# Own rows by indirect transfer, memory turned in x's place, restaged weight splits, in a two-layer encoder on 8 cores

**Trace summary.** How to read it: one execution, slowest core, us unless ns; L and a number is a source line. 1 busy time by engine, 2 the same in 40 slices (tenths; PEclk the granted TensorE clock), 3 DMA queues, 4 the chain that set the end, 5 groups by cost and what they waited for, 6 DMA issues and landing times. The chain is left out here.

```text
span 1068.2 us, 16189 instructions; the slowest of 8 cores (1063.4 to 1068.2 us)
## 1 busy us (share of the span) xinstructions
PE 1020.5 (96%) x5972; PEld 867.8 (81%) x5972; DVE 606.9 (57%) x1178; ACT 476.7 (45%) x909; POOL 325.1 (30%) x170
## 2 busy tenths in 40 slices
PE   7999999998999999999999999999999988999997
PEld 7898999878888788888888888888888788877664
DVE  4546656674546667663156531642573667878672
ACT  3246756766455353222122321223454755655541
POOL 0543232113343224534444444443216103000000
PEclk9999999999999999999999999999999999999999
DMA  7421121212332123333323233233355115768981
GB/s 233 139 80 40 41 60 40 80 40 60 99 118 80 40 79 99 97 101 99 98 79 107 92 99 98 99 99 99 115 175 165 40 41 179 234 185 282 328 268 61
DMA packets 33915, 122.09 MB, mean 114 GB/s; under 512 B 3760, under 2 KB 3888, under 8 KB 33712
## 3 DMA queue, kind: packets, MB, share of 16 engines
q1 hardware_dynamic: 31968, 114.83, 34.1%
q10 hardware_dynamic: 1872, 6.24, 2.0%
HBM read 120.53 MB, written 0.52 MB: 113 GB/s over the span
## 5 line engine op out<-in xcount | busy, mean ns | idle before, releaser
L850 POOL TENSOR_TENSOR w_lo<-w_landed_tile,w_hi 128x1024 fp32r<-128x1024 f32 x113 | 273.6, 2424 | 446.9 <-ACT w_hi L853 400.6
L1104 PE MATMUL ps<-w_hi,x_turned 128*128 128x256 f32 (+1 forms) x1152 | 262.7, 312 | 8.5 <-DVE x_turned L1708 5.6
L1104 PE MATMUL ps<-x_turned,w_hi 128*128 128x512 f32 (+1 forms) x784 | 240.5, 388 | 0.3 <-DVE x_turned L1708 0.3
L853 ACT CAST w_hi<-w_landed_tile 128x1024 fp32r<-128x1024 f32 x132 | 138.4, 1049 | 185.6 <-PE ps L1104 180.7
L1104 PEld LDWEIGHTS ps<-w_hi,x_turned 128*128 128x128 f32 x1152 | 193.3, 193 | 18.3 <-issue 10.7
L1104 PE MATMUL ps<-w_lo,x_turned 128*128 128x256 f32 (+1 forms) x576 | 174.8, 304 | 0.0
L1104 PEld LDWEIGHTS ps<-x_turned,w_hi 128*128 128x128 f32 x784 | 145.6, 188 | 30.0 <-DVE x_turned L1708 0.7
L1104 PE MATMUL ps<-w_hi,regions 128*128 128x512 f32 (+1 forms) x532 | 159.5, 378 | 1.0 <-DVE regions L1708 0.7
L1104 PE MATMUL ps<-x_turned,w_lo 128*128 128x512 f32 (+1 forms) x392 | 151.8, 387 | 0.0
L1104 PEld LDWEIGHTS ps<-w_lo,x_turned 128*128 128x128 f32 x576 | 111.4, 193 | 3.1 <-issue 0.2
L1104 PEld LDWEIGHTS ps<-w_hi,regions 128*128 128x128 f32 x532 | 97.9, 188 | 19.3 <-ACT regions L853 0.9
(11 more groups left out here) (167 smaller groups left out, 1391.7 us busy)
## 6 DMA issues: line engine op xcount, KB each, us to landing
w_landed_tile<-weights_dram SPq DMA_DIRECT2D x154, 512.0 KB, 3.6
x_residual<-weights_dram SPq DMA_DIRECT2D x40, 512.0 KB, 6.1
scratch<-weights_dram SPq DMA_DIRECT2D x8, 512.0 KB, 8.3
probs<-weights_dram SPq DMA_DIRECT2D x6, 512.0 KB, 7.7
masks_conv_pick<-weights_dram SPq DMA_DIRECT2D x4, 512.0 KB, 5.7
attention_out<-weights_dram SPq DMA_DIRECT2D x4, 512.0 KB, 9.0
masks_conv_pick<-later_dram ACTq DMA_DIRECT2D x1, 1560.0 KB, 7.6
x_residual<-x_in_dram SPq DMA_DIRECT2D x4, 256.0 KB, 8.8
```

The lines of the kernel that those rows point to most:

```text
L850: ins = eng.tensor_tensor(lo, src, hi.bitcast(F32), ALU.subtract)
L853: ins = eng.copy(hi, src) if plan.engines[i][0] == "act" else eng.tensor_copy(hi, src)
L1104: ins = pe.matmul(dst, lhsT, rhs, start=start, stop=stop, skip_group_check=True)
```

**Timings so far.**

| | us |
|---|---|
| median of 3 runs | 1069.63 |
| the profiled execution's own time | 1070.31 |
| its span, slowest core (all cores 1063.4 to 1068.2) | 1068.2 |
| TensorE matmul busy | 1020.5 (96%) |
| VectorE busy | 606.9 (57%) |
| ScalarE busy | 476.7 (45%) |
| GpSimd busy | 325.1 (30%) |

**Task.**

```python
def trunk(x, mem, ...):
    for l in range(2):
        x = x + token_mixer(rms_norm(x, g_mix[l]), ...)        # window attention A (8 heads) + dilated attention B (8 heads)
        x = x + cross_attention(rms_norm(x, g_cross[l]), mem, ...)  # 4 heads, keys and values from rms_norm(mem) @ w_ckv
        x = x + conv_ffn(rms_norm(x, g_ffn[l]), ...)           # D_FF 2816, conv of width 3 over tokens on the gate
    return rms_norm(x, g_final)
```

**Modification.** The own rows: x is copied to DRAM, two halves of the columns, as layer 1's squares read it, and the own rows come back by two indirect transfers. The picking product and its matrix go. The memory of layer 1 is fetched before layer 0's last down product, squared and scaled inside its first half, and turned during layer 1's second chunk into the place that x had (`MEM_TURNED`). Turns of blocks go two at a time but for `mix`. The landing ring grows in two steps (2 and 3 slots), the first at layer 1's first tiles. Splits for the five more slots are placed at STAGED items inside the attention and not after it. WARM loses fillers.

```diff
-    ("turn", 1, "qk", "B0", 1, 1): (3, NEXT), ("qkv", 1, "B1", 1, 0, 1): (9, 3), ("turn", 1, "mem", 0, 0): (6, NEXT),
-    ("turn", 1, "mem", 1, 0): (6, NEXT), ("memv", 1, 0, 0): (8, NEXT), ("turn", 1, "probs", "B1", 3): (4, NEXT),
-    ("turn", 1, "heads", "B1", 0): (5, NEXT), ("turn", 1, "out", 4): (14, NEXT), ("score", 1, "X", 0): (8, NEXT),
+    ("turn", 1, "qk", "B0", 1, 1): (3, NEXT), ("qkv", 1, "B1", 1, 0, 1): (9, 3), ("turn", 1, "probs", "B1", 3): (4, NEXT),
+    ("turn", 1, "heads", "B1", 0): (3, NEXT), ("turn", 1, "out", 4): (4, NEXT), ("score", 1, "X", 0): (2, NEXT),
...
+STAGED = (("take", 1, "B1", 0),) + (("normalise", 1, "B1", 0),) * 3 + (("rstd", 1, "ob"),) * 3
...
-    return [("turn", l, what, k) for k in range(k0, k1, (2 if what == "ox" else 4) if l else 1)]
+    return [("turn", l, what, k) for k in range(k0, k1, blocks_turned(what) if l else 1)]
+def blocks_turned(what):
+    return 4 if what == "mix" else 2
...
+        memory = flat(memory_turned(1)[:-4])
+        if g == len(GROUPS) - 1:
+            items += memory[:2]
...
+            if (g, c) == (len(GROUPS) - 1, 0):
+                items += down[:size // 2] + memory[2:] + down[size // 2:]
...
-    items += [("rstd", l, "mix_all"), ("masks", l), ("sinks", l)] + flat(chunk[0][8:])
-    memory = memory_turned(l)
-    items += [("pick", l, 0), ("pick", l, 1)] + flat(memory[:2])
-    items += flat(chunk[1][:8]) + squares(l, "mix") + flat(chunk[1][8:10]) + [("rstd", l, "mix")] + flat(chunk[1][10:])
-    items += turns(l, "mix", 0, KD) + flat(interleave(chunk[2], memory[2:-4]))
+    memory = memory_turned(l)[-4:]
+    items += [("ownrows", l, 0), ("ownrows", l, 1), ("rstd", l, "mix_all"), ("masks", l), ("sinks", l)]
+    items += flat(chunk[0][8:]) + flat(chunk[1][:2]) + flat(interleave(chunk[1][2:12], memory)) + squares(l, "mix") + flat(chunk[1][12:])
+    items += turns(l, "mix", 0, KD) + flat(chunk[2][:4]) + [("rstd", l, "mix")] + flat(chunk[2][4:])
...
-    items += weave(steps[:4], fill[20:]) + weave(steps[4:5], memory[-4:-3]) + weave(steps[5:6], memory[-3:-1])
-    items += weave(steps[6:7], memory[-1:] + values[:4] + [squares_of(l, "oa"), [("rstd", l, "oa")]])
-    items += weave(steps[7:], values[4:KD] + [turns(l, "out", 0, 4)] + values[KD:] + lin_items(l, "outa", 0) + lin_items(l, "outa", 1))
+    items += weave(steps[:5], fill[20:]) + weave(steps[5:7], values[:KD] + [squares_of(l, "oa"), [("rstd", l, "oa")]])
+    items += weave(steps[7:9], [turns(l, "out", 0, 4)] + values[KD:])
+    items += weave(steps[9:], lin_items(l, "outa", 0) + lin_items(l, "outa", 1))
...
-    items += [("q1", l, 2, k) for k in range(4, KD)] + [("rawq", l, 2)] + flat(keys[12:]) + [("turn", l, "q1", 2)]
+    items += [("q1", l, 2, k) for k in range(4, KD)] + [("rawq", l, 2)] + flat(keys[12:13]) + [("turn", l, "q1", 2)]
+    items += flat(keys[13:])
...
-        whole_at = [MASKS[:, 2 * SEQ:2 * SEQ + TILE], SCR[:, 0:TILE], SCR[:, TILE:2 * TILE], AO[:, 3 * TILE:4 * TILE],
-                    PR[:, 0:2, :].rearrange("p a c -> p (a c)"), PR[:, 2:4, :].rearrange("p a c -> p (a c)")]
+        more_landing = [AO[:, 3 * TILE:4 * TILE], MASKS[:, 2 * SEQ:2 * SEQ + TILE]]
+        more_landing += [XT_WHOLE[:, n * TILE:(n + 1) * TILE] for n in (1, 2, 3)]
+        whole_at = [SCR[:, 0:TILE], SCR[:, TILE:2 * TILE]] + [X[:, t, :] for t in range(NT)]
...
+                elif it[0] == "ownrows":
+                    c = it[2]
+                    pool.wait_ge(rows_landed, 16)
+                    pool.wait_ge(x_copied[c], 16 * NT)
+                    pool.indirect_dma_start(XQ[:, c * 512:c * 512 + 512], None, x_copy[c][:, :],
+                                            bass.IndirectOffsetOnAxis(ROWS[:, 0:1], 0)).then_inc(own_landed[c], 16)
...
-                elif kind == "pick":
-                    c = it[2]
-                    dense_free(it)
-                    pe.wait_ge(later_landed, 16)
-                    for t in range(NT):
-                        ins = mm(PS[:, dense_bank(it), :], PICK[:, t, :], X[:, t, c * 512:c * 512 + 512],
-                                 t == 0, t == NT - 1)
-                    ins.then_inc(acc_ready, 1)
...
+                    if what == "mix_all":
+                        act.dma_start(x_copy[c][t * P:(t + 1) * P, :], src).then_inc(x_copied[c], 16)
```

More of the change, by code:

```diff
@@ L57 @@
 W_MORE, WHOLE_SLOTS = 5, 6
+IN_MORE_L1, IN_MORE_LATE = 2, 3
 DENSE_BANKS = 3
@@ L68 @@
 FIRST_COLS = P + GAIN_COLS + DEPTH * HA + NT + 1
-LATER_COLS = MASK_COLS + DEPTH * 4 * NF + NT * P
+LATER_COLS = MASK_COLS + DEPTH * 4 * NF
 R_A, R_B0, R_XK, R_W, R_COLS = 0, 6144, 10240, 2048, 12288
@@ L293, in first_layer @@
         made = max(made, upto)
+        memory = flat(memory_turned(1)[:-4])
+        if g == len(GROUPS) - 1:
+            items += memory[:2]
         for c in range(2):
             down = [("down", l, g, c, j) for j in range(size // 2)] + [("add", l, f"down{g}", c, t) for t in range(NT)]
-            if (g, c) != (len(GROUPS) - 1, 1):
+            if (g, c) == (len(GROUPS) - 1, 0):
+                items += down[:size // 2] + memory[2:] + down[size // 2:]
+            elif c == 0 or g < len(GROUPS) - 1:
                 items += down
@@ L459, in on_tensor_engine @@
         return it[2] == "X" or it[3] % 2 == 0
-    return it[0] in ("turn", "values", "value", "pick") or tile_of(it) is not None
+    return it[0] in ("turn", "values", "value") or tile_of(it) is not None
 def sums_of(it):
@@ L469, in sums_of @@
         return ("rawq",) + it[1:3]
-    if kind == "pick":
-        return it
     if kind == "lin" and it[5] == 0:
@@ L481, in down_bank, with places_in_ring @@
     return 0 if (what, c) == (f"down{len(GROUPS) - 1}", 1) else DOWN_BANK
[L484 to L495, removed]
+def places_in_ring(n, slots, growths):
+    order, held, size, out = list(range(slots)), {}, slots, []
+    for i in range(n):
+        for grow, more in growths:
+            if i == grow:
+                order = list(range(size, size + more)) + order
+                size += more
+        slot = order.pop(0)
+        order.append(slot)
+        out.append((slot, held.get(slot)))
+        held[slot] = i
+    return out
 def direct(tile):
@@ L533 @@
 }
+STAGED = (("take", 1, "B1", 0),) + (("normalise", 1, "B1", 0),) * 3 + (("rstd", 1, "ob"),) * 3
 class Plan:
     def before_split(self, i):
-        s = before_in_ring(self.split_index[i], W_SLOTS, W_MORE, self.grow_w)
+        s = self.w_places[self.split_index[i]][1]
         return None if s is None else self.split_tiles[s]
@@ L547, in before_landing @@
             return self.whole_tiles[n] if n >= 0 else None
-        s = before_in_ring(self.split_index[i], IN_SLOTS, IN_SLOTS, self.grow_in)
+        s = self.in_places[self.split_index[i]][1]
         return None if s is None else self.split_tiles[s]
@@ L564, in __init__ @@
         self.whole_index = {i: s for s, i in enumerate(self.whole_tiles)}
-        self.grow_in = next(self.tile_index[tile_of(it)] for it in items if it[:4] == ("qkv", 1, "B0", 2)) + IN_SLOTS
+        self.first_l1 = next(self.tile_index[tile_of(it)] for it in items if it[:4] == ("qkv", 1, "A", 2))
+        last_rotated = next(self.tile_index[tile_of(it)] for it in items if it == ("qkv", 1, "B1", 2, KD - 1, 1))
+        late = last_rotated + 1 + IN_SLOTS + IN_MORE_L1
+        self.in_places = places_in_ring(len(self.split_tiles), IN_SLOTS,
+                                        [(self.first_l1, IN_MORE_L1), (late, IN_MORE_LATE)])
         attended = items[:items.index(("values", 1, "B1", 0))]
         self.grow_w = sum(ends_tile(it) for it in attended) + W_SLOTS
+        self.w_places = places_in_ring(len(self.split_tiles), W_SLOTS, [(self.grow_w, W_MORE)])
         chunk_first = {}
@@ L577, in __init__ @@
             if last is None:
-                last = "attention done" if s >= W_SLOTS else "start"
-            elif i >= self.grow_w + W_MORE:
+                last = "start"
+            if 0 <= s - self.grow_w < len(STAGED):
+                last = STAGED[s - self.grow_w]
+            elif i >= self.grow_w + len(STAGED):
                 last = max(last, i - SPLIT_AHEAD)
@@ L588, in __init__ @@
         ended = told = 0
+        held, done = [], set()
         for it in items:
+            done.add(it)
             if it in WARM:
@@ L596, in __init__ @@
             if told < ended and on_tensor_engine(it):
-                self.items += after.get(told, [])
-                told += 1
-            if it == ("values", 1, "B1", 0):
-                self.items += after["attention done"]
+                now = after.get(told, [])
+                if now and STAGED[-1] not in done and now[0][2] > self.grow_w:
+                    held += now
+                else:
+                    self.items += now
+                told += 1
+            if it in STAGED:
+                self.items += after[it]
+            if it == STAGED[-1]:
+                self.items += held
+                held = []
```

(72 more changed lines are left out.)

**Effect.** Change in run time: +1.4%.

The changed kernel is slower: the two comparable executions took 1083.42 and 1085.00 us, against 1069.23 to 1070.13 us before, a ratio of 1.0135 with a 95% interval of [1.0111, 1.0160]. (Three more executions, at 1169.83, 1178.15 and 1186.06 us, had the cores of one die at a mean granted clock of 0.81 to 0.88 and are left out of this ratio, as such executions of the kernel before are.)

What follows compares the result with a forecast made beforehand. TensorE was taken to bound the kernel, busy 206.68 of 225 us between 735 and 960 us. The sum was 1069.6 - 6.5 - 4.5 - 1 + 2 = 1059.6 us; predicted 1059.5 us, between 1054 and 1066 us.

Steps and rivals of the forecast that it cites:

- The picking product, 6.5 us: Sixteen TensorE passes picking the own rows, alone from 755.85 to 762.32 us, go: 6.5 us gained, called certain.
- the 2 us taken off for ScalarE's copies and GpSimd's waits: Eight copies of x to DRAM issued by ScalarE, and pool engine splits waiting for them, were to cost 2 us.
- strongest way to slower: Pool engine's wait holds its splits, layer 1's smaller landing ring starves split products: TensorE waits 12 us more; slower 0.06.
- The fillers, 4.5 us: 38 filler calls dropped, 9.2 us of TensorE; part covers waits, so half, 4.5 us, was taken as gain, called likely.
- the short waits, 1 us: Finer turns of two blocks may close another 1 us of TensorE's 18 us idle between 735 and 960 us.
- the sum's three gains: The predicted gains: picking passes gone 6.5 us, fillers dropped 4.5 us, idle time closed by finer turns 1 us.

**Why the prediction was wrong.**

**The main cause.** The prediction was 1059.5 us, faster; the kernel took 1083 to 1085 us, slower. The restaged splits put four VectorE splits of weights (894.2 to 901.0 us), where there had been two, ahead of the addition of the first half of the output projection in layer 1, whose rows TensorE turns next for the cross attention (the cross turn). TensorE stood still for 5.3 us, against 0.25 us before. Its clock fell to half at that wait, for 3.4 us on four cores and 6.8 us on the other four, and on three of four pairs of cores it went to 0.81 of full speed a few us later and stayed there for some 162 us, to near the end. Cores of the same execution that escaped the 0.81 ended at 1058.5 and 1064.0 us, the others at 1078.6 to 1083.2 us: about 20 us. Moving two of the four splits behind the addition brought the kernel to 1063.6 us; a delay of 5.7 us at the same place in the kernel before brought that one from 1069.5 to 1095.8 us.

**The step that failed.** "With the memory scaled in layer 0 and the splits made inside attention rather than in a burst after it, I take half", half of what the dropped filler products took: the prediction counted both moves as help, and asked of neither what it stands in front of on VectorE. All engines follow one list, so an instruction moved forward in it delays whatever follows it on its engine. The four splits held the addition back by 6.8 us, 4.4 us more than the two of before. The memory's root and scaling, placed between the last down product and its additions, had the additions end at 731.9 us, where before they ended at 723.8 us, and TensorE waited 4.6 us on the slowest core (3.0 to 4.7 us on the eight). Both could have been read in the diff: `memory[2:]` comes behind the three products and in front of the four additions, and three entries of `STAGED` name the root of ob, just ahead of that addition. Putting the memory behind the additions, alone, took the kernel from 1.35% to 0.78% slower.

**What the sum left out.** It priced waits at their length. On the core that was read before, no wait of TensorE in layer 1 is over 2 us and the clock never falls there, so nothing in the sum could hold a fall. (Cores 0, 2, 3 and 7 of that execution do show 3.4 us of half clock each, core 7 at 856 us and the others starting between 925 and 929 us; they had not been looked at. So half clock does not need a long wait either, and with the wait cut to 3.0 us it still came on every core. What those short falls did not bring was the 0.81.) The place to ask what a fall would cost is wherever a move lengthens a wait and a dense stretch follows.

**The cores that kept their clock ended in the predicted range by luck.** 1058.5 and 1064.0 us lie between 1054 and 1066 us, but they hold two waits of 3.0 to 5.3 us with half clock that the sum didn't have, and gains that are larger than its own.

**The picking product, 6.5 us: right in kind.** The own rows come by two indirect transfers (3.3 and 6.2 us to landing), and no wait of TensorE names them. On core 6, GpSimd's waits for the copies of x were 2.6 and 7.2 us, and no long wait of TensorE follows from them: the 2 us taken off for ScalarE's copies and GpSimd's waits cover no cost that a row shows. What the prediction named as its strongest way to slower, 1072 us with the splits starved behind GpSimd's wait, did not happen; the splits that did harm were on VectorE.

**The fillers, 4.5 us, and the short waits, 1 us: too small.** With the memory moved behind the additions of the last down product, TensorE was ready for the cross turn at 888.6 us on core 6, against 908.4 us before (the turn's start less its wait): 20 us ahead, where the sum's three gains make 12. The picking product is 6.5 us of that. 32 of the 38 dropped filler calls stand ahead of this point, 7.7 us at 0.12 us a pass, and the time in which TensorE ran nothing between 735 us and this point did not grow without them but fell, from 13.3 to 9.4 us. So the fillers had covered little, and the short waits gave back 3.9 us and not 1. Putting all 38 calls back made TensorE 5.3 us later at this point, on the average of the eight cores, and the kernel took 1088.1 us and not 1083 to 1085 us (the intervals of the two ratios to before overlap). The end does not see all of the 20 us: with the memory moved and a 4.6 us filler in the wait ahead of the cross turn, cores at full clock end at 1048 to 1056 us, against 1063 to 1069 us before, some 13 us earlier.

**The fillers were not the missing piece.** Putting all fillers of before back left the 5.3 us wait: 38 calls at other places do not help. Twenty calls in the wait itself gave 1063.2 us.

**How the page on the clock bears on it.** The Trainium skill, "TensorE: Matmul & The Clock Gate", section "HAM oscillation — how this bites in real kernels", warns of idle gaps of the array between dense matmuls, which bring its clock to half. The trace agrees: half clock comes with the 5.3 us gap on all eight cores. The same page of the Trainium skill, section "Seeing it yourself", states a third level, 13/16 of full clock, as a peak-current limit that takes a whole die. The level agrees with the measured 0.81; the extent does not, as here it took cores by pairs, once a single pair of a die, and the measurement decides.

**What to carry to other kernels.**

When work is moved in a list that all engines follow, look at each engine for what now waits behind it, first of all small additions on which TensorE's next turn hangs; a long elementwise instruction goes behind such an addition, not in front. Put into the kernel before, where TensorE is busy for 96% of the span, a new wait of 6 us was not a cost of 6 us but of 26 us. Shortening the wait is the surer cure: with two splits moved none of 16 pairs of cores fell to 0.81. Filling that very wait with unused products helped as well (1 of 16 fell), though with the memory also moved 5 of 16 fell again. And look at spans and clocks of all cores: the slowest one, at 1083.2 us, hides that others of the same execution ended at 1058.5 and 1064.0 us.

**What the runs showed of the hardware that I had not expected.**

- The 0.81 level lasts and then ends by itself. On all 30 cores that show it, in five profiled executions, it goes on for 160.5 to 162.8 us (interrupted on some by 3.4 or 6.8 us of half clock), whether it begins at 899 us or at 921 us, while TensorE works on past its end.
- It comes to pairs of cores (0 and 1, 2 and 3, 4 and 5, 6 and 7): on both of a pair it begins within 0.2 us, each by its own start, and lasts equally long to 0.1 us. Pairs with a mean clock of 0.97 or less: 4 of 8 after, 7 of 16 with the fillers put back, 9 of 16 with the memory moved, 13 of 16 with the gap put into the kernel before; 1 of 16 with a filler in the gap, none of 16 with two splits moved, 5 of 16 with both the filler and the memory moved. In the twelve executions of the kernel before that took 1068.5 to 1070.8 us, none of 48 pairs was. It is not unknown to that kernel, though: in an execution of 1104.66 us cores 2 and 3 had a mean clock of 0.962 and ended at 1086.9 and 1086.6 us, as a pair that goes to 0.81 would; no trace of it shows the stretch itself. So a gap makes the level frequent; it is not its only source.
- It needs no half clock ahead of it: with the filler in the gap and the memory moved, cores 2 and 3 went from full clock to 0.81 at 899 us, 6 us after a wait of 0.8 us. What sets it off there stays open.
- Which pairs? In the four profiled executions with a gap of over 5 us, the pairs whose two cores resumed within 2.6 us of each other, each by its own start (13), all went to 0.81, of the three further apart one did. That was found afterwards and no run was made to test it. The pair that fell with the filler and the moved memory resumed 0.3 us apart, but another there that resumed 1.9 us apart did not fall. With two splits moved, the cores of each pair were 3.9 us or more apart, so how much of that kernel's escape is the shorter gap and how much the spread stays open.
- Splits on VectorE and GpSimd seem to take turns. A split on VectorE that takes 1.2 us elsewhere took 3.40 us (from 895.30 us), and one on GpSimd from 894.31 us took 3.32 us where it mostly takes 2.4 us, while the VectorE split before them, started at 894.16 us, took its usual 1.23 us. By these rows the first went alone, then GpSimd's, then VectorE's second. An estimate from them: of the gap's 5.3 us some 2 us are this.
